# Weight casts moved into the gate blocks, and an output row's normalisation dealt out anew to ScalarE, VectorE and GpSimd

### What does this kernel compute?

```python
def hybrid_layer(x, mod, w_in, ...):
    u = layer_norm(x) * (1.0 + scale[:, None]) + shift[:, None]
    q, k, v, z_a, bg, cg, xin, z_c = jnp.split(jnp.einsum('bsd,de->bse', u, w_in), IN_SPLITS, axis=-1)
    o = diff_attention(q, k, v, lam, rel_bias)             # (B,S,H,2d), then RMS norm per head
    y_attn = o.reshape(...) * jax.nn.silu(z_a)
    y_conv = short_conv(bg, cg, xin, conv_w) * jax.nn.silu(z_c)
    # the last stage of the kernel, with silu(z_a) above
    g_a, g_c = jnp.split(jax.nn.sigmoid(jnp.einsum('bsd,de->bse', u, w_gate) + b_gate), 2, axis=-1)
    merged = (g_a * jnp.einsum('bse,ed->bsd', y_attn, w_branch[0])
              + g_c * jnp.einsum('bse,ed->bsd', y_conv, w_branch[1]))
    out = jnp.einsum('bsd,de->bse', merged, w_out)
    return layer_norm(DEEPNORM_ALPHA * x + (1.0 + gate[:, None]) * out, ln_gain, ln_bias)
```

### What was edited?

The six casts that stood inside `za(0)` go, and the twelve casts are placed in the first tile's gate blocks, 2, 3, 3, 1, 1, 1, 1 and 0 of them. For an output row, VectorE makes a bias of minus mean times reciprocal deviation in the new tile `nb`, ScalarE applies it with the scale in one Identity activation, VectorE multiplies by the gain `lg_rep`, and GpSimd adds `lb_rep`. Before, VectorE normalised and GpSimd did both the product and the sum.

```diff
@@ tiles of the last stage
+            nb2 = [sy(f"nb{i}", [128, 1]) for i in range(2)]
@@ in za(j)
-                    if j == 0 and m >= 2:
-                        z_cast()
@@ at the end of each gate block
                     if j == 0:
-                        z_cast()
+                        for _ in range((2, 3, 3, 1, 1, 1, 1, 0)[dmb]):
+                            z_cast()
@@ output rows, behind the statistics
                     sc.add("pool", TT(rs2[o][:], rs2[o][:], mhalf[:, 0:1], ALU.pow), reads=["mhalf"], writes=[("rs", o)])
                     rk = [("rr", o, 0), ("rr", o, 1)]
-                    sc.add("dve", TS(rr[o], rr[o], mv2[o][:, 0:1], rs2[o][:, 0:1], ALU.subtract, ALU.mult),
-                           reads=[("mq", o), ("rs", o)], writes=rk)
-                    sc.add("pool", TT(rr[o], rr[o], lg_rep[:], ALU.mult), reads=["lg_rep"], writes=rk)
+                    sc.add("dve", STT(nb2[o][:], mv2[o][:, 0:1], -1.0, rs2[o][:, 0:1], ALU.mult, ALU.mult),
+                           reads=[("mq", o), ("rs", o)], writes=[("nb", o)])
+                    sc.add("act", ACTV(rr[o], rr[o], AF.Identity, bias=nb2[o][:, 0:1], scale=rs2[o][:, 0:1]),
+                           reads=[("nb", o), ("rs", o)], writes=rk)
+                    sc.add("dve", TT(rr[o], rr[o], lg_rep[:], ALU.mult), reads=["lg_rep"], writes=rk)
                     sc.add("pool", TT(rr[o], rr[o], lb_rep[:], ALU.add), reads=["lb_rep"], writes=rk)
```

### Where does the old version spend its time?

One profiled execution on the slowest core, in us unless ns is written; L12 is line 12 of the kernel. 1 busy time (PEld: TensorE's weight loads), 2 busy tenths in 40 slices (PEclk: granted clock), 3 DMA queues, 4 the chain that ended last, 5 costly groups with the idle time before them and its releaser, 6 DMA issues.

```text
span 3875.4 us, 90510 instructions; the slowest of 8 cores (3855.0 to 3875.4 us)
## 1 busy us (share of the span) xinstructions
PE 3738.9 (96%) x34254; PEld 2091.6 (54%) x34254; DVE 1414.8 (37%) x3498; ACT 2348.0 (61%) x2753; POOL 493.2 (13%) x455
## 2 busy tenths in 40 slices
PE   6999999999999999999999999999999979999997
PEld 2444444566666666666666666666444434444443
DVE  3455554322232332222323233223555534333333
ACT  1222222899999999999999999998111121222211
POOL 0000000000000000000000000000222214333335
PEclk7899999999999999999999999999999989999999
DMA  8999999420102002011020020000122153222221
GB/s 248 164 141 163 157 151 117 80 71 16 61 18 82 18 17 71 18 39 49 17 72 17 17 72 6 28 7 17 55 77 87 49 161 115 78 77 77 99 81 72
DMA packets 228724, 286.77 MB, mean 74 GB/s; under 512 B 109347, under 2 KB 187683, under 8 KB 222156
## 3 DMA queue, kind: packets, MB, share of 16 engines
q1 hardware_dynamic: 220304, 263.22, 30.9%
q10 hardware_dynamic: 7996, 17.75, 1.5%
HBM read 196.78 MB, written 84.16 MB: 72 GB/s over the span
## 4 chain that ended last, share of the span: by engine, by line
PE 89%; DVE 3%; DMA 3%; issue 2%; POOL 2%; ACT 1%; DVEq 0%; POOLq 0%; SPq 0%; ACTq 0%
PE ps L225 88%; POOL wX L239 1%; PE ps L228 1%; ACT PB L236 1%; DMA wX<-w_gate 1%; DMA ksb<-w_ada 1%; DMA uo<-w_ada 0%; DMA wX<-x_own 0%; DVE PB L239 0%; DMA out<-wX 0%; DVE wX L244 0%; DVE wX L247 0%; DVE TX L243 0%; DMA stgA<-w_in 0%; DVE XO L247 0%
## 5 line engine op out<-in xcount | busy, mean ns | idle before, releaser
L236 ACT ACTIVATE PB<-ps 128x1024 bf16<-128x1024 f32 (+1 forms) x2176 | 1964.3, 1066 | 35.2 <-PE ps L225 16.7
L225 PE MATMUL ps<-VT,PB 128*128 128x129 bf16 x16896 | 1351.0, 221 | 20.4 <-DVE PB L239 20.1
L225 PEld LDWEIGHTS ps<-VT,PB 128*128 128x128 bf16 x16896 | 971.3, 97 | 466.2 <-issue 452.7
L225 PE MATMUL ps<-QT,KT 64*128 64x256 bf16 x8704 | 844.0, 268 | 22.4 <-ACT PB L236 3.3
L225 PE MATMUL ps<-uTc,wX 128*128 128x512 bf16 x2560 | 559.1, 379 | 0.0
L239 DVE TENSOR_TENSOR PB<-PB,TPb 128x768 bf16<-128x768 bf16 (+2 forms) x376 | 144.4, 406 | 1015.0 <-ACT PB L236 1014.9
L225 PEld LDWEIGHTS ps<-QT,KT 64*128 64x128 bf16 x8704 | 295.6, 93 | 267.0 <-issue 60.0
L225 PEld LDWEIGHTS ps<-uTc,wX 128*128 128x128 bf16 x2560 | 250.2, 98 | 300.1
L239 POOL TENSOR_TENSOR MQ<-MQ,mhalf 128x2 f32<-128x2 f32 x128 | 90.8, 709 | 1951.9 <-DVE MQ L247 1951.9
L225 PE MATMUL ps<-uT,wk 128*128 128x512 bf16 x1024 | 236.9, 391 | 8.9 <-DVE uT L244 6.4
L225 PE MATMUL ps<-wv,uT 128*128 128x512 bf16 x1024 | 231.9, 388 | 6.2 <-DVE wv L250 4.4
(11 more groups left out here) (119 smaller groups left out, 2736.6 us busy)
## 6 DMA issues: line engine op xcount, KB each, us to landing
xt<-x_kv SPq DMA_DIRECT2D x16, 2048.0 KB, 17.5
stgW<-w_in SPq DMA_DIRECT2D x20, 1024.0 KB, 5.6
v_scr<-vsb SPq DMA_DIRECT2D x64, 260.0 KB, 17.8
VT<-v_scr SPq DMA_DIRECT2D x32, 520.0 KB, 9.5
kT_scr<-ksb SPq DMA_DIRECT2D x16, 1024.0 KB, 14.5
KT<-kT_scr SPq DMA_DIRECT2D x32, 512.0 KB, 9.1
uTc<-uT_scr SPq DMA_DIRECT2D x16, 1024.0 KB, 7.0
wX<-x_own ACTq DMA_DIRECT2D x32, 512.0 KB, 3.9
```

The costliest lines, as they stand in the source:

```text
L225: return lambda e: e.matmul(out, lhsT, rhs, start=start, stop=stop)
L236: return lambda e: e.activation(out, in_, func, **kw)
```

### What were the times without the change?

| what | before |
|---|---|
| time, median of 3 runs (lowest to highest) | 3873.69 us (3868.68 to 3876.06) |
| the profiled execution | 3876.91 us, span of its slowest core 3875.4 us |
| TensorE busy over the span | 3738.9 us (96%) |
| VectorE, ScalarE, GpSimd busy | 1414.8, 2348.0, 493.2 us |
| last stage: GpSimd, product with the gain, 128x1024 f32, x32 | 75.3 us, 2354 ns each |
| last stage: GpSimd, sum with the bias, 128x1024 f32, x32 | 75.2 us, 2349 ns each |
| last stage: VectorE, normalisation, 128x1024 f32, x32 | 26.0 us, 812 ns each |
| last stage: ScalarE, sigmoid of the first gate, 128x512 f32, x64 | 44.1 us, 689 ns each |
| last stage: ScalarE, loads of an activation table, x15 | 19.2 us, 1283 ns each |
| loads of x_own, x32, issue to landing | 3.5 / 3.9 / 7.7 us (least, median, most) |

### Did it help?

Change in run time: +1.6%.

The changed kernel is slower, by some 1.6%: its ratio to the kernel before is 1.0155, 95% interval 1.0116 to 1.0195, which on 3873.69 us is about 3934 us.

What follows compares the result with a forecast made beforehand. TensorE was taken to set the last stage's pace, with ScalarE's held x_own loads and sigmoids delaying it at tile boundaries: 3873.7 - 24 + 91 + 9 + 5 = 3955 us, range 3928 to 3980.

Steps and rivals of the forecast that it cites:

- the two waits at the stage's start: Last stage's start: TensorE's waits of 8.47 and 12.70 us go, with lower-clock matmuls behind them; about 24 us off.
- each load of x_own waits for the end of the previous row's normalisation: Output rows: ScalarE issues each x_own load only after the previous row's normalisation, making some 9.8 us a row.
- the load is the reason: Output rows: the load's issue behind the normalisation stretches a row; loads ahead would give at most 6.6 us, about 3860 us.
- the next tile's first sigmoid stands behind the last normalisation and holds the third gate block: Tile boundaries: TensorE reaches the third gate block at 3555.3 instead of 3542.4; 13 us at each of seven, 91 us.
- the last tile loses 9 us more: Stage's end: three row periods take 29.4 us instead of 20, slightly less behind them; 9 us more.
- matmuls at the lower clock add 5 us: Last stage: some matmuls at the lower clock after the new waits may add 5 us.
- One reading in it: Last stage before the change: TensorE sets the pace, standing still for less than a microsecond between tiles.
- The forecast's other way out: Output rows: x_own issues not held, GpSimd sheds a 2.34 us pass a row; about 3847 us; faster given 0.06.
- The rival that remained plausible: Output rows: VectorE's added product, 1.23 us a row, is the price; normalisation back on VectorE stays above 3880 us.

### Why was the prediction right in direction and size, and which terms were off?

The main cause of the slower time is ScalarE's normalisation of the output rows. It depends on statistics that come late, from VectorE and GpSimd, and ScalarE's other work, the loads of x_own and the next tile's sigmoids, stands behind it in program order. With the normalisation alone put back on VectorE, all else of the change kept, the last stage fell from 777.2 to 714.8 us; with the casts alone changed it took 712.0 us. So 62 of the 65 us that the new row costs go with this one placement; some 5 of them are the later first load of a tile, told in the next point, which the kernel with the normalisation put back does not have.

- **That the two waits at the stage's start go, about 24 us.** Right: from the stage's first matmul to the first load of x_own 88.5 us instead of 111.3, 22.8 us less. With the casts alone changed the whole stage gained only 16.4 us, as TensorE's waits for the rows' sums at the tile boundaries rose from 3.1 to 10.4 us on core 5: the first load of x_own of a tile landed about 1 us later there. The changed kernel has this too. Over its seven boundaries the rows' first sums start 36.0 us in all after the rows' first matmuls, before 30.9 (medians over the cores). In both kernels the load of oT for a later tile is issued 0.03 to 0.07 us behind that load of x_own in tiles 3 to 5, before it was 0.14 us; no run moved it, so this is not shown to be the cause.
- **That each load of x_own waits for the end of the previous row's normalisation, so that a row takes 9.8 us.** The mechanism was right and the size off: a row took 8.0 to 8.2 us. The step that failed is the end of the pass. The load was issued at 3537.30, 0.07 us after the pass started at 3537.23, while the pass ran on for 1.24 us; and issue to sum then took 3.56 us (3540.86 less 3537.30), not 4.1. The Trainium skill, "PSUM — Partial Sum Buffer", section "Engine vs sequencer instructions", says that the sequencer waits only until earlier instructions are dispatched, not until they complete; it says so of a nop that raises a semaphore, and this issue of a load behaves the same way in the trace, 0.07 us behind the start of the pass. The wait for the row's statistics holds the issue all the same, since the pass itself cannot start before them.
- **That the load is the reason.** The prediction put most weight on it, and this was too much. With the loads issued one row ahead the stage fell by 24.5 us, from 777.2 to 752.7; the row still took 7.03 us, because VectorE then stood 1.5 us for ScalarE before its product, and the next sum comes behind that product in VectorE's order.
- **That the next tile's first sigmoid stands behind the last normalisation and holds the third gate block.** Right, and tested by itself. With the loads ahead and the product on GpSimd, where the rows waited for no load between them and VectorE no longer for ScalarE, the stage still took 757.8 us, and TensorE waited up to 4.2 us a tile for that sigmoid. Normalising only the fourth row on VectorE took 39 us off. The sum had 13 us a boundary, 91 in all; measured were 9.4 in the tile read (37.75 against 28.37 us from the rows' first matmul to the third gate block) and 67.8 over all seven on core 5 (265.4 against 197.6), since the rows are shorter than forecast. Some 5 us of this, 9 on core 5, are the later first load of a tile, for which the prediction had no term: it made up for a part of the row's over-sizing, and to that extent the forecast was lucky.
- **That the last tile loses 9 us more.** Measured 4.9 us, for the same reason: three row periods of 8.2 to 8.9 us instead of 9.8.
- **That matmuls at the lower clock add 5 us.** At the boundaries they added nothing. In the tile read, eight matmuls behind the wait of 4.59 us took 3.57 us instead of 1.89, but the next block had to wait for the sigmoid anyway, so that the slower matmuls only filled that wait; at all seven boundaries of core 5 a wait of 0.54 to 1.80 us for the sigmoid came last, and the third block ran in 3.61 us. The windows of the changed kernel on core 5 show the tile read (stretch, its length, TensorE busy with its number of matmuls, granted clock, DMA share, GB/s):

```profile
3542.00:3550.00 8.00, 3.41 (x17) 0.86 0.37 134
3550.00:3557.00 7.00, 5.79 (x16) 0.68 0.18 75
3557.00:3565.00 8.00, 8.00 (x38) 1.00 0.17 67
```

The granted clock had a mean of 0.68 of full speed in the stretch behind the long wait, between its levels of 1.2 and 2.4 GHz, and was back at 1.00 when the third block began. With the product on GpSimd and the loads ahead it was otherwise: there the long wait was the one for the sigmoid itself, no further wait came behind the slow matmuls to hide them, and the third block took 5.30 us instead of 3.61, at a granted clock of 0.68.

The measured terms add up: -22.8 + 67.8 + 4.9 is 49.9 us, and the last stage of core 5 grew by 49.8 (from 729.1 to 778.9). On 3873.7 us that gives about 3924 us, where cores 4 to 7 of the profiled execution show spans of 3910.4 to 3922.5 us; the timed runs, from 3923.5 to 3940.9 us, lie at that sum or above it. The forecast of 3955 us lay above because the row was put 1.6 us too long and because the slower matmuls cost nothing. One reading in it was a little off: between tiles TensorE stood still for up to 1.4 us in the kernel before, not for less than one; no term rests on it. The forecast's other way out, a kernel of about 3847 us if the loads were not held, did not come true: they were held until the pass could start, and even with the loads ahead the kernel stayed slower than before.

The rival that remained plausible, VectorE's added product of 1.23 us a row, is refuted as the main cause: with that product kept and the normalisation on VectorE the stage took 714.8 us. Some 9 us may be its price: that kernel's seven boundaries took 206.6 us in all against 197.2 before. This part was not tested by itself.

### What carries over to other kernels?

An engine with a low busy share is not free to take work: ask what stands behind the new instruction in its program order, and whether its input comes late. Here 39.7 us of work on an engine that had been busy for 21% of the stage held bank evacuations and loads, and cost some 60 us; with loads and VectorE's wait out of the way, moving just the one row ahead of the next tile's sigmoids to another engine gave back 39. When a wait is removed and the time stays, look for the same wait under another engine's name.

### What was not expected of the hardware?

- A DMA issue on ScalarE's queue comes 0.07 us after the start of the pass that precedes it, not at its end (3537.23 and 3537.30, where the pass runs for 1.24 us; 0.02 to 0.12 us over all the rows of the changed kernel). So an issue is held by what the pass waits for, not by its length.
- The pass of 128x1024 float32 from SBUF to SBUF, with a bias and a scale of one value a partition, takes 1240 ns on ScalarE. The Trainium skill, "ScalarE: Activation LUTs", section "What ACT_TABLE_LOAD costs", gives 0.833 ns an element beside about 280 ns with one such operand and about 93 ns for each further one; as an estimate from that page, 1226 ns, and the trace agrees.
- Identity between Silu and Sigmoid brought no further table load: the last stage has 15 before and 15 after, 1283 ns each.
